# A chunked delta-rule scan on one core: eight slots one after the other, against four pairs of slots with the kinds of matmul kept apart

### Which function is being tuned?

```python
proj = jnp.einsum('btd,de->bte', h, w_in)              # 1024 -> r | k | v | loras | pool | gates
...
def step(S, inp):                                       # 16 heads of 64, 512 tokens
    r_t, w_t, k_t, v_t, kk_t, a_t = inp
    sa = jnp.einsum('bhvk,bhk->bhv', S, kk_t)
    S = (S * w_t[:, :, None, :]
         - sa[..., None] * (kk_t * a_t)[:, :, None, :]
         + v_t[..., None] * k_t[:, :, None, :])
    y = jnp.einsum('bhvk,bhk->bhv', S, r_t)
    return S, y
...
y = group_norm(y) * gn_w + gn_b + sum(r * k * r_k) * v
y_rwkv = (y * g) @ w_branch_rwkv
```

### Which lines change?

Two slots (2p and 2p+1) are made a pair. `first_half(p)` holds all 48 k-steps of the pair, the small 128-wide products of both slots, the group norm of the pair before and three of the four blocks of `gram` products. `second_half(p)` holds all else of both slots, 64x64 products alone, in turns: one block of the even slot, one of the odd. Each slot of a pair has its own buffers and four PSUM banks for the scan (the odd slot takes those of `PJ`); the buffers of the elementwise chain (XR, XK, KB, K2, KKN, SM, LNB, LC) stay single and serve both. The three blocks of the pool projection that filled the last slot now come behind the scan. VectorE, ScalarE and GpSimd are put in the matching order. From the diff:

```diff
...
+            ORDER6 = ((0, K_), (0, R_), (1, K_), (1, R_), (0, V_), (1, V_))
+            HOME6 = (2, 0, 2, 0, 2, 1)
...
+                def dense(n, pj, k0, k1):
...
                     for k in range(k0, k1):
                         mm = kstep(pe, PQ[pj], slot_of(n), k, Hh, Hl, k, k == 0, k == KT - 1, nb)
                     if k1 == KT:
                         mm.then_inc(S("prj"), 1)
...
+                def first_half(p):
+                    c0, c1, n = 2 * p, 2 * p + 1, B_RKV + 6 * p
...
+                    else:
+                        dense(n, 2, 0, 2)
+                        pe.wait_ge(S("yf"), 2 * p)
+                        lora(c0)
+                        dense(n, 2, 2, 5)
+                        pe.wait_ge(S("sigw"), c0 + 1)
+                        center(c0 - 2)
+                        dense(n, 2, 5, KT)
+                        center(c0 - 1)
+                        pe.wait_ge(S("wk"), p)
+                        dense(n + 1, 0, 0, 5)
+                        ss(c0)
+                        dense(n + 1, 0, 5, KT)
+                        pe.wait_ge(S("ssm"), c0 + 1)
+                        variance(c0 - 2)
+                        pe.wait_ge(S("xs"), n + 1)
+                        dense(n + 2, 2, 0, 2)
+                        variance(c0 - 1)
+                        dense(n + 2, 2, 2, 6)
+                        pe.wait_ge(S("yq"), 2 * (c0 - 2) + 2)
+                    bo(c0)
+                    dense(n + 2, 2, 6, KT)
+                    pe.wait_ge(S("xs"), n + 2)
+                    dense(n + 3, 0, 0, 2)
+                    pe.wait_ge(S("boc"), c0 + 1)
+                    pe.wait_ge(S("ssm"), c0 + 1)
+                    after(pe, "yq", 2 * c0)
+                    after(pe, "lnv", c0)
+                    lora(c1)
+                    dense(n + 3, 0, 2, 6)
+                    ss(c1)
+                    dense(n + 3, 0, 6, KT)
+                    if p == 0:
...
+                    gate(c0)
+                    pe.wait_ge(S("xs"), n + 3)
+                    dense(n + 4, 2, 0, KT)
+                    bo(c1)
+                    gate(c1)
+                    pe.wait_ge(S("boc"), c1 + 1)
+                    dense(n + 5, 1, 0, 3)
+                    pe.wait_ge(S("xs"), n + 5)
+                    gram_b(0, c0)
+                    pe.wait_ge(S("gte"), c1 + 1)
+                    gram_k(0, c0)
+                    dense(n + 5, 1, 3, 6)
+                    pe.wait_ge(S("xs"), n + 4)
+                    gram_b(1, c1)
+                    dense(n + 5, 1, 6, KT)
+
...
+                def x_step(p, s, lv):
+                    pe.wait_ge(S("mo"), nth(10, p, lv - 1, s))
...
+                    else:
+                        pe.wait_ge(S("ti"), nth(8, p, lv - 2, s))
+                    for j in order(lv):
+                        r, q = x_pos(lv, j)
+                        ti = j if lv == 1 else flat(x_pos(lv - 1, j))
+                        for h in range(2):
+                            mm = pe.matmul(BANKS[s][r][b_at(lv, h, j), q * C:(q + 1) * C], MO[s][bp(h, j), lv % 2, j, :], TI[s][bp(h, j), ti, :],
+                                           start=True, stop=True)
+                    mm.then_inc(S("mm_x"), 1)
...
+                def ti_step(p, s, lv):
+                    pe.wait_ge(S("xi"), nth(12, p, lv, s))
+                    pe.wait_ge(S("tt"), nth(12, p, lv - 1, s))
...
-                    nxt, prv = c + 1 < KT, c > 0
-                    done = [0]
-
-                    def dense(n):
-                        for st in range(done[0], done[0] + n):
-                            project(num(c + 1, st // KT), st // KT % 2, st % KT, st % KT + 1)
-                        done[0] += n
...
-                        for j in order:
-                            r, q = x_pos(lv, j)
-                            ti = j if lv == 1 else flat(x_pos(lv - 1, j))
-                            for h in range(2):
-                                mm = pe.matmul(B[r][b_at(lv, h, j), q * C:(q + 1) * C], MO[bp(h, j), lv % 2, j, :], TI[bp(h, j), ti, :],
-                                               start=True, stop=True)
-                        mm.then_inc(S("mm_x"), 1)
-                        dense(2 if lv == 3 else 3)
...
+                def second_half(p):
+                    c0, c1 = 2 * p, 2 * p + 1
+                    a_turn(0, c0)
+                    m_turn(0, c0)
+                    m_copy(0, c0)
+                    a_turn(1, c1)
+                    m_turn(1, c1)
+                    pe.wait_ge(S("xs"), num(c1, V_) + 1)
+                    gram_k(1, c1)
+                    x_step(p, 0, 1)
+                    x_step(p, 1, 1)
+                    ti_step(p, 0, 1)
+                    aside(p, 0, 1)
+                    m_copy(1, c1)
+                    tt_step(p, 0, 1)
+                    ti_step(p, 1, 1)
+                    aside(p, 1, 1)
+                    for lv in range(2, LEVELS):
+                        x_step(p, 0, lv)
+                        tt_step(p, 1, lv - 1)
+                        x_step(p, 1, lv)
+                        if lv < LEVELS - 1:
+                            ti_step(p, 0, lv)
+                        aside(p, 0, lv)
+                        tt_step(p, 0, lv)
+                        if lv < LEVELS - 1:
+                            ti_step(p, 1, lv)
+                        aside(p, 1, lv)
+                    tt_step(p, 1, LEVELS - 1)
...
+                def first_half(p):
+                    c0, c1, n = 2 * p, 2 * p + 1, B_RKV + 6 * p
+                    lora(c0)
...
+                    split(n + 3)
+                    slide(p, 1)
+                    split(n + 4)
+                    key_log(c0)
...
+                    key_root(c0)
+                    if p > 0:
+                        y_root(c0 - 2)
+                        y_root(c0 - 1)
+                    slide(p, 2)
+                    square(c1)
+                    lora(c1)
+                    decays(c1)
+                    key_log(c1)
+                    slide(p, 3)
+                    key_root(c1)
...
+                def first_half(p):
+                    c0, c1, n = 2 * p, 2 * p + 1, B_RKV + 6 * p
+                    after(dve, "mm_y", 2 * p)
...
+                        y_low(c0 - 1)
+                        lo(n + 2)
+                    key_gain(c0)
+                    cumulate(c0)
+                    if p > 0:
+                        square_low(c0 - 2)
+                    slide(p, 0)
...
+                    unit_key(c0)
+                    removal(c0)
+                    slide(p, 2)
+                    if p > 0:
+                        for step in range(3):
+                            group(c0 - 2, step)
+                            group(c0 - 1, step)
+                    key_low(c1)
+                    key_gain(c1)
+                    cumulate(c1)
+                    key(c1)
+                    norm_floor(c1)
+                    dve.wait_ge(S("smpa"), c1)
+                    slide(p, 3)
+                    bonus_in(c1)
+                    key_scaled(c1)
+                    read_out(c1)
+                    unit_key(c1)
+                    removal(c1)
...
+                    b_mask(c0)
+                    m_zero(c0)
+                    k_mask(c0)
+                    b_mask(c1)
+                    m_zero(c1)
...
```

More of the change, by code:

```diff
@@ L555, in build @@
             XR = sb("XR", [P, TN], ctx=sc)
-            XK = sb("XK", [P, TN], ctx=sc)
-            VX = sb("VX", [P, TN], ctx=sc)
+            VX = [sb(f"VX{s}", [P, TN], ctx=sc) for s in range(2)]
             SW = sb("SW", [P, TN], ctx=sc)
@@ L583, in build @@
[L583 to L586, removed]
+            BV = sb("BV", [P, 4, T], ctx=sc)
+            ARI = [sb(f"ARI{s}", [P, NJ, 3, C], ctx=sc) for s in range(2)]
+            BK = [sb(f"BK{s}", [P, NJ, 2, C], ctx=sc) for s in range(2)]
+            BP = [sb(f"BP{s}", [P, NJ, 3, C], ctx=sc) for s in range(2)]
+            MO = [sb(f"MO{s}", [P, 2, NJ, C], ctx=sc) for s in range(2)]
@@ new lines, in build @@
+            TI = [sb(f"TI{s}", [P, NJ, C], ctx=sc) for s in range(2)]
+            WK = sb("WK", [P, 2, C], ctx=sc)
+            CTRR = sb("CTR", [P, P], F32R, ctx=sc)
+            KP = [place(f"KP{s}", [P, NJ, 3, C], "XK", 3 * T * s) for s in range(2)]
+            AW = [place("AWS0", [P, NJ, 2, C], "LNB"), place("AWS1", [P, NJ, 2, C], "SW")]
+            XI = [place(f"XI{s}", [P, NJ, C], ("RAW", "Wh")[s], 3 * D) for s in range(2)]
+            VT = [place(f"VT{s}", [P, NJ, C], ("RAW", "Wh")[s], 3 * D + T) for s in range(2)]
@@ new lines, in build @@
+            TT = [place(f"TT{s}", [P, NJ, C], "Wl", 3 * D + T * s) for s in range(2)]
+            W = [place(f"WS{s}_", [P, NJ, 2, C], f"MO{s}") for s in range(2)]
+            QM = [place(f"QM{s}", [P, NJ, 2, C], f"BK{s}") for s in range(2)]
+            SS = TI
+            YF = [place(f"YF{s}", [P, T], ("RAW", "Wh")[s], 3 * D) for s in range(2)]
```

(253 more changed lines are left out.)

902 lines of the change are left out of this document (356 added, 546 removed).

### What did one profiled run look like?

The page is one execution under the profiler, slowest core; times in us unless marked ns, Lnnn a source line. Parts: engine busy times, 40 slices in busy tenths (PEclk is TensorE's granted clock), DMA queues, the critical chain, the costliest instruction groups (busy, mean ns, idle before and its releaser), DMA issues.

```text
span 1123.1 us, 35037 instructions
## 1 busy us (share of the span) xinstructions
PE 1078.1 (96%) x15522; PEld 1014.0 (90%) x15522; DVE 711.7 (63%) x1164; ACT 493.9 (44%) x814; POOL 86.5 (8%) x144
## 2 busy tenths in 40 slices
PE   4889999999999999999999999999999999999996
PEld 3878888888888888899999999999999999999996
DVE  5566677686776765469915566777776677722236
ACT  1465354463644534353333343665544545422221
POOL 0002203031130302000000000000000000000000
PEclk9899999999999999999999999999999999999998
DMA  9720202112020302189886642142323333262221
GB/s 324 228 78 5 65 4 65 41 27 65 4 65 7 97 4 60 40 245 237 251 233 184 225 132 92 55 130 84 110 79 95 93 95 95 84 185 85 85 61 76
DMA packets 188271, 117.69 MB, mean 105 GB/s; under 512 B 6709, under 2 KB 180427, under 8 KB 187986
## 3 DMA queue, kind: packets, MB, share of 16 engines
q1 hardware_dynamic: 158341, 100.63, 30.3%
q10 hardware_dynamic: 29788, 14.90, 4.9%
HBM read 108.39 MB, written 7.31 MB: 103 GB/s over the span
## 4 chain that ended last, share of the span: by engine, by line
PE 55%; DVE 2%; ACT 0%; issue 0%; DVEq 0%; ACTq 0%
PE PJ L235 34%; PE BB L235 10%; PE PJ L1718 4%; PE PJ L227 2%; PE BB L1630 1%; PE BB L227 1%; DVE XP L2350 0%; DVE XP L2347 0%; PE BB L1825 0%; PE BB L1614 0%; PE BB L1711 0%; PE BB L1834 0%; PE BB L1637 0%; ACT HR L2004 0%; PE PJ L1730 0%
## 5 line engine op out<-in xcount | busy, mean ns | idle before, releaser
L235 PE MATMUL PJ<-Hh,Wh 128*128 128x260 f32 (+1 forms) x1152 | 249.1, 297 | 3.1 <-DVE Hl L514 2.9
L235 PE MATMUL PJ<-Hl,Wh 128*128 128x260 f32 (+1 forms) x1152 | 233.7, 284 | 0.0
L235 PE MATMUL PJ<-Hh,Wl 128*128 128x260 f32 (+1 forms) x1152 | 232.7, 283 | 0.0
L235 PEld LDWEIGHTS PJ<-Hh,Wh 128*128 128x128 f32 x1152 | 177.1, 189 | 16.5 <-issue 8.3
L2153 DVE TENSOR_TENSOR Wl<-RAW,Wh 128x1024 fp32r<-128x1024 f32 (+2 forms) x101 | 117.0, 1160 | 100.8 <-ACT Wh L1886 97.6
L235 PEld LDWEIGHTS PJ<-Hh,Wl 128*128 128x128 f32 x1152 | 179.4, 189 | 0.0
L235 PEld LDWEIGHTS PJ<-Hl,Wh 128*128 128x128 f32 x1152 | 178.9, 189 | 0.0
L1886 ACT ACTIVATE Wh<-RAW 128x1024 fp32r<-128x1024 f32 (+2 forms) x101 | 101.8, 1008 | 159.0 <-PE PJ L235 130.8
L1401 POOL TENSOR_TENSOR MO<-BP,CST 128x512 f32<-128x512 f32 x40 | 62.1, 1559 | 293.1 <-DVE KP L1264 243.1
L2532 DVE SCALAR_TENSOR_TENSOR ACC<-ACC,CP 128x512 f32<-128x512 f32 x88 | 66.1, 751 | 24.3 <-ACT ACC L2101 22.7
L235 PE MATMUL BB<-Hh,Wh 128*128 128x260 f32 x352 | 71.5, 284 | 0.3 <-PEq L241 0.3
(11 more groups left out here) (423 smaller groups left out, 2154.3 us busy)
## 6 DMA issues: line engine op xcount, KB each, us to landing
RAW<-in_w_in_dram SPq DMA_DIRECT2D x46, 512.0 KB, 5.0
RAW<-in_ffn_up_dram SPq DMA_DIRECT2D x44, 512.0 KB, 3.9
AD<-in_ada_w_dram ACTq DMA_DIRECT2D x21, 512.0 KB, 6.4
RAW<-in_ffn_down_dram SPq DMA_DIRECT2D x16, 512.0 KB, 4.0
AW<-in_ada_w_dram SPq DMA_DIRECT2D x2, 2048.0 KB, 14.1
RAW<-in_w_branch_rwkv_dram SPq DMA_DIRECT2D x8, 512.0 KB, 4.1
RAW<-in_w_out_dram SPq DMA_DIRECT2D x8, 512.0 KB, 4.1
RAW<-in_ada_w_dram ACTq DMA_DIRECT2D x7, 512.0 KB, 4.9
```

The lines of the kernel that those rows point to most:

```text
L235: mm = pe.matmul(out[:, b, 0:nb[b]], w[:, slot, kw, :], x[:, kx, c0:c0 + nb[b]], start=first and w is Wh and x is xh, stop=last and w is Wl)
```

### How long did it take before?

| | before |
|---|---|
| median of three runs | 1124.55 us (1122.11 to 1126.63) |
| span of the profiled execution | 1123.1 us |
| TensorE busy (products, weight loads) | 1078.1 us (96%), 1014.0 us (90%) |
| VectorE, ScalarE, GpSimd busy | 711.7, 493.9, 86.5 us |
| 226 to 273 us, 47 us of the scan: TensorE, VectorE, ScalarE, GpSimd busy | 46.45, 34.43, 23.20, 10.20 us |
| granted TensorE clock in that stretch | 1.00 |

### Faster or slower?

Slower: a run takes 5.6% more time than it did.

The kernel became slower: 1186.63 us, the median of four runs (1183.63 to 1193.73), against 1125.17 us of the kernel before run beside it, a ratio of 1.056 (95% interval 1.0522 to 1.0598).

A forecast was written before the change was run, and what follows sets the result against it. It took what TensorE issues to bound the scan: four pairs of 98 us make 392 against 385 for eight slots, some 7 us come back, so no change. It predicted 1124 us, 1100 to 1150.

The forecast's parts named there:

- A change between the two kinds of product and back: In the scan's slots: each costs about 0.37 us, about 22 a slot, 8 us; the pair removes nearly all 16 us.
- the second half was summed: Second half of a pair: blocks 23.5 us, wider blocks and state steps about 8, waits 10, together 42 us.
- Exposed reads are the risk of the second half: Second half: PSUM reads of about 0.7 us, two a level, no longer covered by dense products; 10 us of waits estimated.
- The way named for a slower end: Each pair waits 5 us more than estimated, in which case the kernel ends at about 1145 us.
- The row from which a read was put at 0.7 us: Profile row cited for the time of one PSUM read in the second half, about 0.7 us.
- The first half takes about 56 us with 9 us of waits: First half of a pair: k-steps 34.6 us, small and gram products about 12.5, waits about 9.
- Some 7 us come back at the ends of the scan: First projection with its stalls, about 25 us, goes into the pairs; 17.3 us of pool k-steps move behind the scan.
- The sum is no change: Whole kernel: four pairs at 392 us against eight slots at 385, some 7 us back; 0.23 chance of within 0.5%.

### Why was the prediction wrong?

The main cause of the 61.5 us: a second half without dense products asks for instructions faster than TensorE gets them. Its blocks have 64 instructions (16 float32 products, two records and two weight loads each) and run in 0.47 us, 256 instructions in 1.9 us; 256 new ones came every 3.5 to 3.9 us. With the same columns in a quarter of the instructions, and every wait and read left in place (other values, since one chunk's weights serve four), the kernel took 1118.0 us instead of 1186.6, and a second half 39.7 us instead of 58.1. A stretch of such products with no wait at all, put into the kernel before, stopped after every 128 and restarted every 3.45 to 3.73 us, each time 1.27 to 1.53 us after the end of a packet of 256 instructions. The prediction's sum had no term for the instructions.

On the unit of 256 the Trainium skill agrees: its page "Runtime: NRT & Kernel Launch", section "Instruction fetch mechanics", says that an engine's instructions are refilled in 16 KiB blocks of 256. It also says that the next block is fetched while the current one runs, so that the crossing is mostly hidden. The trace agrees on the fetching ahead: in the stretch without waits the next packet began 1.05 to 1.52 us after a restart, while the current 256 ran. On the hiding it agrees only where the 256 last long enough: in the kernel before, at one packet in 5.2 us, such idle time came to 2.1 us in the whole scan. Where the 256 run in about 2 us the idle stretch after them was mostly 1.2 to 1.6 us, and the measurement decides.

Point by point:

- *A change between the two kinds of product and back costs 0.37 us, 8 us a slot, and the pair saves it.* Blocks in a row did run at 0.47 us. But a block costs 0.47 us only while there are instructions, and that was the step that failed: the second half was summed as 50 blocks at 0.47, 8 us of wider and state products and 10 us of waits, 42 us. It took 58.1. With few instructions it took 39.7, but that the 42 us come near this is in part luck: the waits were 3.0 us and not 10, while TensorE was busy for 36.2 us where 31.5 had been summed. That the saved changes were worth 16 us a pair is not shown by itself.
- *Exposed reads are the risk of the second half* (VectorE and ScalarE read each product out of PSUM before the next can use it, and nothing dense covers that now). They are there, and small: waits for VectorE and ScalarE came to 3.0 us in a second half once instructions were no longer short. The way named for a slower end, 1145 us, was 5 us more of waits in each pair, since the elementwise chain must end before the second half and nothing dense is left in it; it was not the one that came. (The row from which a read was put at 0.7 us, line 1248, is no read of PSUM; the size was right all the same, since the copies of products out of PSUM took as long:)

```profile
L1298 DVE COPY TT<-BB 128x512 f32<-128x512 f32 x5 | 3.4, 687 | 3.2 <-PE BB L889 3.2
```

- *The first half takes about 56 us with 9 us of waits, above all for the odd slot's chain.* It took 58.3 us, with 5.8 us of waits for the squared keys and a mean granted clock of 0.91; the prediction had no term for the clock. Moving the odd slot's key chain ahead of the group norm on VectorE brought the kernel 5 us and moved the waits elsewhere.
- *Some 7 us come back at the ends of the scan.* The pairs cost 4 x (115.0 - 96.2) = 75 us and the kernel lost 61.5, so by difference it was about 14. With few instructions in both kernels the same difference, from single runs in part, is about 7: 4 x (96.2 - 94.2) = 8 us for the pairs, and 0.9 for the kernel.
- *The sum is no change.* Without the lack of instructions it is: few instructions in both kernels give 1118.0 us after and 1117.1 before, and a pair there takes 96.2 us where two slots take 94.2.

What stays open is how much of the 18.4 us of a second half is the idle time itself and how much the granted clock that falls with it. The idle time of the pair that the profile puts down to "issue", to no wait that it shows, is 14.7 us; the clock's mean was 0.94 in that half and 1.00 with few instructions.

The trace of before held the instruction packets, but TensorE hardly had to wait for them there: 9 of them came in 47 us of the scan, for 1125 products and 1127 loads, one in 5.2 us. The only signs were idle stretches put down to "issue" inside runs of 64x64 blocks, 2.1 us from the first slot's end to the last one's.

### What carries over to other kernels?

Before small products are gathered in one stretch, count their instructions as well as their columns: here 256 arrived in about 3.7 us, so blocks that use them up in 1.9 us ran at about half their pace where nothing else stood between them, and a second half took 58.1 us instead of 39.7. Large products between small ones do not only cover the reads of other engines, they also let the next instructions arrive; here the changes between the two were put at 16 us for two slots, and the stretch without them lost 18.4. An idle time put down to "issue" inside a block without waits, at a constant count of instructions, is the sign of it, and fewer, wider products are the remedy. Here that is shown for the time alone: the kernel with the wider products computed other values, and no run writes this recurrence so with the right ones.

### What did the runs show of the hardware?

- 512 float32 products of 64x64 that go to one bank on one pair of quadrants took 0.89 us a block of 16, over two banks and four quadrants 0.52 us between the stops (2.09 us for four blocks, ends included). Which of the two, bank or quadrants, makes the difference is not shown.
- The granted clock falls to its lower level, 1.2 GHz, behind idle stretches that before did not have. In the first half, when the squared keys were late (311 to 316 us, TensorE busy 1.16 of 5.00 us):

```profile
311.00:316.00 5.00, 1.16 (x6) 1.11 (x6) 5.00 (x8) 1.55 (x3) 0.99 (x1) 0.81 0.00 0
316.00:321.00 5.00, 5.00 (x21) 4.62 (x21) 1.88 (x4) 4.58 (x9) 0.00 (x0) 0.50 0.01 3
321.00:326.00 5.00, 5.00 (x43) 5.00 (x43) 4.93 (x9) 2.91 (x4) 1.14 (x3) 1.00 0.46 131
```

In the 5 us after the wait, at a granted clock of 0.50, TensorE began 21 products; in the 5 us after that, at 1.00, 43. Of the same kind of product, a part of a k-step, one began every 0.44 us at 0.50 and every 0.24 to 0.25 us at 1.00.
